# Second norm of a decoder layer: which engine multiplies, scales and rounds its tiles

**Profiler page.** The page is one execution under the profiler, slowest core; times in us unless marked ns, Lnnn a source line. Parts: engine busy times, 40 slices in busy tenths (PEclk is TensorE's granted clock), DMA queues, the critical chain, the costliest instruction groups (busy, mean ns, idle before and its releaser), DMA issues.

```text
span 521.3 us, 9832 instructions; the slowest of 8 cores (518.2 to 521.3 us)
## 1 busy us (share of the span) xinstructions
PE 471.5 (90%) x3890; PEld 431.8 (83%) x3890; DVE 382.2 (73%) x636; ACT 256.6 (49%) x484; POOL 161.7 (31%) x122
## 2 busy tenths in 40 slices
PE   2478799999999999999979939999999999999993
PEld 0164699988998999888869938899999999999992
DVE  0124857699899998982775687876788888888855
ACT  2252686657767664634683234433434343434334
POOL 0001303011001222113151553444363636363502
PEclk9999799999999999979998969999999999999998
DMA  8999936578777777583267615499965555554002
GB/s 217 328 324 302 312 106 179 170 207 247 193 216 212 218 203 203 162 228 97 82 191 226 183 47 150 143 268 254 269 190 183 183 181 184 183 184 138 1 1 81
DMA packets 28061, 97.06 MB, mean 186 GB/s; under 512 B 3312, under 2 KB 4848, under 8 KB 27760
## 3 DMA queue, kind: packets, MB, share of 16 engines
q1 hardware_dynamic: 28016, 96.43, 63.1%
HBM read 95.37 MB, written 1.05 MB: 185 GB/s over the span
## 4 chain that ended last, share of the span: by engine, by line
PE 78%; DVE 8%; ACT 7%; DMA 5%; issue 2%; DVEq 0%; SPq 0%; ACTq 0%
PE ps L530 23%; PE ps L532 21%; PE ps L531 21%; PE ps L559 3%; DMA arena<-in_wk 3%; DVE low L1269 3%; DMA raw<-in_rows 2%; PE ps L635 2%; ACT w_hi L972 2%; PE ps L573 1%; DVE h_lo L1544 1%; PE ps L664 1%; PE ps L747 1%; PE ps L850 1%; ACT wk_hi L1020 1%
## 5 line engine op out<-in xcount | busy, mean ns | idle before, releaser
L530 PE MATMUL ps<-h_hi,w_hi 128*128 128x258 f32 (+1 forms) x576 | 170.1, 295 | 11.4 <-DVE h_lo L1624 8.3
L1269 DVE TENSOR_TENSOR low<-raw,w_hi 128x1024 fp32r<-128x1024 f32 (+1 forms) x99 | 159.9, 1649 | 9.4 <-ACT w_hi L972 9.1
L532 PE MATMUL ps<-h_hi,low 128*128 128x258 f32 (+1 forms) x576 | 166.1, 288 | 0.0
L531 PE MATMUL ps<-h_lo,w_hi 128*128 128x258 f32 (+1 forms) x576 | 166.1, 288 | 0.0
L530 PEld LDWEIGHTS ps<-h_hi,w_hi 128*128 128x128 f32 x576 | 111.3, 193 | 18.2 <-issue 13.6
L532 PEld LDWEIGHTS ps<-h_hi,low 128*128 128x128 f32 x576 | 111.9, 194 | 0.0
L531 PEld LDWEIGHTS ps<-h_lo,w_hi 128*128 128x128 f32 x576 | 111.5, 194 | 0.1
L438 POOL TENSOR_TENSOR low<-raw,w_hi 128x1024 fp32r<-128x1024 f32 x27 | 70.6, 2613 | 119.3 <-ACT w_hi L972 119.3
L972 ACT ACTIVATE w_hi<-raw 128x1024 fp32r<-128x1024 f32 (+1 forms) x104 | 103.4, 1030 | 0.2
L530 PE MATMUL ps<-km_hi,w_hi 128*128 128x256 f32 x288 | 83.3, 289 | 1.8 <-DVE low L1269 1.2
L532 PE MATMUL ps<-km_hi,low 128*128 128x256 f32 x288 | 81.4, 283 | 0.0
(11 more groups left out here) (208 smaller groups left out, 617.1 us busy)
## 6 DMA issues: line engine op xcount, KB each, us to landing
raw<-in_rows SPq DMA_DIRECT2D x48, 512.0 KB, 8.9
raw<-in_wup SPq DMA_DIRECT2D x44, 512.0 KB, 4.8
raw<-in_win SPq DMA_DIRECT2D x24, 512.0 KB, 7.3
raw<-in_wdown SPq DMA_DIRECT2D x22, 512.0 KB, 4.8
raw<-in_xt SPq DMA_DIRECT2D x14, 512.0 KB, 10.5
raw<-in_xp SPq DMA_DIRECT2D x14, 512.0 KB, 5.0
raw<-in_wout SPq DMA_DIRECT2D x8, 512.0 KB, 6.0
resid<-in_xw SPq DMA_DIRECT2D x1, 1152.0 KB, 20.4
```

Source lines behind the costliest of these rows:

```text
L530: mm(dst, wh, xh, start=start, stop=False)
L531: mm(dst, wh, xl, start=False, stop=False)
L532: return mm(dst, wl, xh, start=False, stop=stop)
L1269: V.tensor_tensor(low_of(SLABS[s])[:, 0:n], raw_of(SLABS[s])[:, 0:n], w_hi[SLOT[s]][:, 0:n].bitcast(F32), ALU.subtract).then_inc(sem["lo_d ...
```

**Old kernel.**

- time, median of 2 runs: 530.19 us (523.67 and 536.71)
- profiled execution: 523.03 us
- its span, slowest core: 521.3 us (cores 518.2 to 521.3)
- PE busy: 471.5 us, 90%
- DVE busy: 382.2 us, 73%
- ACT busy: 256.6 us, 49%
- POOL busy: 161.7 us, 31%
- chain that ended last: PE 78%, DVE 8%, ACT 7%, DMA 5%

**Task.**

```python
# mixer sub-layer first: x = x + gt1 * (concat(gla, conv) @ w_out)
h = modulate(rms_norm(x, norm2_g), sh2, sc2)      # h*(1+sc2)+sh2, the part that is changed
z = causal_depthwise_conv(h @ w_up, ffn_dw_w, ffn_dw_b)   # width 3
z_gate, z_val = split(z, 2)
x = x + gt2 * ((silu(z_gate) * z_val) @ w_down)
return rms_norm(x, final_g)
```

**Modification.**

`normed(k)` is the product of `resid` and `rstd_b`, until now done by DVE for k = 0, 2, 4 and by GpSimd for the other five. DVE does all eight now. Scale and shift (`scale2`, `mod`), until now one DVE instruction a tile, become two ScalarE activations: one writes the rounded `h_hi`, one writes `hx` in place; before, ScalarE only copied `hx` to `h_hi`. GpSimd does no product; ahead of the low half of the second value slab it waits for `h2_lo` to reach 7 (it waited for `rstd2` there and then multiplied). DVE's order is new as well.

```diff
--- before.py
+++ after.py
@@ -136,7 +136,6 @@
 SLOT, BEFORE = _placed(SLABS, HI_FOR, NPS)
 
 BY_VECTOR = 6
-X2_POOL = (1, 3, 5, 6, 7)
 TAPS_POOL = 4
 TAP_ORDER = [(_g, _k) for _g in range(4) for _k in range(1, TAPS if _g < 3 else TAPS - TAPS_POOL + 1)]
 TAP_AT = {t: n for n, t in enumerate(TAP_ORDER)}
@@ -210,7 +209,7 @@
     "alr sg_ready u_ready tap first_tap product part qk_in v_in vt_done v_ready low_done state_ready kt_ready sc_ready "
     "o_sq o_scaled oss_ready o_ln o_rstd o_gated o_hi o_lo gate_in gate_ready "
     "mid_added turned_out cent_done cent_sq cent_out var_done gn_ln gn_rstd gn_done gn_silu pin_hi pin_lo pw_out p_hi p_lo "
-    "y_added sq2 sq2_sum ms2_done ln2 rstd2 x2 h2 x2_pool edge h2_hi h2_lo scale2_ready "
+    "y_added sq2 sq2_sum ms2_done ln2 rstd2 x2 h2 edge h2_lo scale2_ready "
     "conv_in conv_mid conv_done silu_done s_prod s_hi s_lo down_done d_added sq3 sq3_sum ms3_done ln3 rstd3 out_ready x3 out_scalar stored"
 ).split()
 
@@ -500,11 +499,7 @@
 
             for s in range(NPS, len(SLABS)):
                 if s == SLAB["val", 0] + 2:
-
-                    pool.wait_ge(sem["rstd2"], 1)
-                    for k in X2_POOL:
-                        nc.gpsimd.tensor_tensor(hx[:, k, EDGE:OUTW], resid[:, k, HALO:W], rstd_b[:, EDGE:OUTW], ALU.mult)\
-                            .then_inc(sem["x2_pool"], 1)
+                    pool.wait_ge(sem["h2_lo"], KD - 1)
                 if HI[s] == "pool":
                     round_hi(s)
                 if LO[s] == "pool":
@@ -1228,8 +1223,10 @@
             act.wait_ge(sem["ms2_done"], 1)
             rstd(rstd_b[:, 0:OUTW], ps[1][:, 0:OUTW], "ln2", "rstd2", 0, 1.0 / D)
             for k in range(KD):
-                act.wait_ge(sem["h2"], k + 1)
-                A(h_hi[:, k, EDGE:OUTW], hx[:, k, EDGE:OUTW], ACT.Copy).then_inc(sem["h2_hi"], 1)
+                act.wait_ge(sem["x2"], k + 1)
+                A(h_hi[:, k, EDGE:OUTW], hx[:, k, EDGE:OUTW], ACT.Identity, scale=scale2[:, k:k + 1], bias=mod[:, 24 + k:25 + k])
+                A(hx[:, k, EDGE:OUTW], hx[:, k, EDGE:OUTW], ACT.Identity, scale=scale2[:, k:k + 1], bias=mod[:, 24 + k:25 + k])\
+                    .then_inc(sem["h2"], 1)
 
             for ht in range(HT):
                 splits(SLAB["val", ht] + 4)
@@ -1592,16 +1589,8 @@
             def normed(k):
                 V.tensor_tensor(hx[:, k, EDGE:OUTW], resid[:, k, HALO:W], rstd_b[:, EDGE:OUTW], ALU.mult).then_inc(sem["x2"], 1)
 
-            def modulated(k):
-                if k in X2_POOL:
-                    dve.wait_ge(sem["x2_pool"], X2_POOL.index(k) + 1)
-                else:
-                    dve.wait_ge(sem["x2"], k // 2 + 1)
-                V.tensor_scalar(hx[:, k, EDGE:OUTW], hx[:, k, EDGE:OUTW], scale2[:, k:k + 1], mod[:, 24 + k:25 + k], ALU.mult, ALU.add)\
-                    .then_inc(sem["h2"], 1)
-
             def modulated_lo(k):
-                dve.wait_ge(sem["h2_hi"], k + 1)
+                dve.wait_ge(sem["h2"], k + 1)
                 V.tensor_tensor(h_lo[:, k, EDGE:OUTW], hx[:, k, EDGE:OUTW], h_hi[:, k, EDGE:OUTW].bitcast(F32), ALU.subtract)\
                     .then_inc(sem["h2_lo"], 1)
 
@@ -1611,27 +1600,23 @@
             normed(0)
             V.tensor_tensor(ends, resid[:, :, W0:HALO], rstd_b[:, 0:EDGE].unsqueeze(1).broadcast_to(each), ALU.mult)\
                 .then_inc(sem["edge"], 1)
-            modulated(0)
+            normed(1)
             dve.wait_ge(sem["edge"], 1)
             V.tensor_tensor(ends, ends, scale_in[:, :].unsqueeze(2).broadcast_to(each), ALU.mult).then_inc(sem["edge"], 1)
-            modulated(1)
+            normed(2)
             dve.wait_ge(sem["edge"], 2)
             V.tensor_tensor(ends, ends, shift_in[:, :].unsqueeze(2).broadcast_to(each), ALU.add).then_inc(sem["edge"], 1)
             modulated_lo(0)
             dve.wait_ge(sem["edge"], 3)
             V.tensor_copy(h_hi[:, :, 0:EDGE], ends).then_inc(sem["edge"], 1)
+            normed(3)
             dve.wait_ge(sem["edge"], 4)
             V.tensor_tensor(h_lo[:, :, 0:EDGE], ends, h_hi[:, :, 0:EDGE].bitcast(F32), ALU.subtract).then_inc(sem["edge"], 1)
-            modulated_lo(1)
-            normed(2)
-            modulated(2)
-            modulated(3)
-            modulated_lo(2)
-            normed(4)
             for k in range(4, KD):
-                modulated(k)
-                modulated_lo(k - 1)
-            modulated_lo(KD - 1)
+                modulated_lo(k - 3)
+                normed(k)
+            for k in range(KD - 3, KD):
+                modulated_lo(k)
 
             for ht in range(HT):
                 splits(SLAB["val", ht] + 3)
```

**After the run.** Faster: a run takes 0.76% less time than it did.

| | before | after |
|---|---|---|
| time, median of all runs | 535.93 us (10 runs) | 533.01 us (11 runs) |
| lowest run | 523.20 us | 518.94 us |
| ratio after to before | | 0.9924, 95% interval 0.9904 to 0.9943 |
| span of core 2 in the profiled execution | 521.3 us | 518.2 us |

All rows are of core 2, whose rows stand above for before. The change is worth 0.76%, 4.0 us of the 523.67 that is the median of the three runs left before (523.20 to 523.74; after, four runs at 518.94 to 519.86), with an interval of 3.0 to 5.0.

The account below looks back on a forecast made before the run. Bound by a serial DVE stretch, slowed by GpSimd, behind TensorE's 8.3 us wait. DVE's 1.7 plus 1.5 us from 301.75, plus 0.24 of issue, start TensorE 3.8 us earlier: 523.0 minus 3.8 is 519.2 us, range 516.5 to 523.5.

Parts of the forecast that it names:

- silence and a DVE list without scale and shift: Before the first up-projection: GpSimd silent and two modulations off DVE, so TensorE starts at 305.2 instead of 309.0, 3.8 us earlier.
- all of it kept to the end: Behind the new start TensorE is busy throughout 340 to 480, so the whole 3.8 us gain lasts: 519.2 us.
- I count from the run of 523: Base of the forecast time: 523.0 us, from which the 3.8 us gain is taken.
- The edge steps: Five small DVE steps on the edge columns ahead of TensorE's release, put at 0.3 us each, 1.5 us together.
- ScalarE's two passes: ScalarE's 0.74 us a tile stays ahead of TensorE, which needs 1.29 us a tile at half clock, 0.73 at full.
- The held slab doesn't bind: GpSimd's delayed slab work, 2.6 us from about 308, is needed only near 315, so it costs nothing.
- late low halves: Rival: held GpSimd work meets DVE's products and first convolution steps at twice their time; gain lost, 524.5 us; no separate chance.
- The clock: TensorE's clock gives nothing more: it fell at 303.6, before the new start too, and returns about 4.4 us after the start.

**Why the change was worth what was forecast and the time itself was missed.**

**Main cause.** The kernel became 0.76% faster (interval 0.57 to 0.96%) mainly because GpSimd no longer works beside DVE while DVE prepares the edge columns that TensorE waits for. DVE's two-operand instructions, casts and scale-and-shift instructions stood still there until GpSimd's running instruction ended: a 16-column cast took 2.24 to 2.31 us and takes 0.17 now. TensorE's wait ahead of the up-projection fell from 8.29 to 3.80 us. With GpSimd's wait for seven low halves alone added to the old kernel, and no work moved, it fell to 5.44 us and the time by 0.47% (ratio 0.9953, interval 0.9933 to 0.9972). The 4.49 us at the start of the up-projection split on core 2 into 2.85 for that wait, 1.48 for GpSimd's five products and the order that DVE then has (5.44 to 3.96; the two were not separated), and 0.16 for scale and shift moved to ScalarE (3.96 to 3.80).

**What the wait is worth at the end is less.** With it alone taken out of the new kernel, TensorE's wait rose to 5.84 us, as GpSimd's slab work then stood in DVE's way at the start. But the last low half, which GpSimd blocks in the new kernel, was free. From the `Exp` that makes `rstd_b` to the end of the core's span it took 217.0 us, against 216.7 in the new kernel, 217.8 in the old kernel with the wait added and 219.8 in the old one. The cores of one execution differ by about 1 us, so the 0.3 us isn't clear of noise. The ratio without the wait, 0.9962, can't be set against 0.9924 either, since the runs of the old kernel that each goes by have medians of 522.49 and 523.67 us.

The Trainium skill, "SBUF — State Buffer", section "Who interferes with whom", says that DVE and GpSimd share a port pair under an exclusive lock, that whoever issues first keeps it for the whole instruction while the other blocks fully, and that DVE's two-input tensor operations and its casts and scalar operations in a two-port mode are the ones concerned. The traces agree: 1.86 us for a 0.43 us product that found a 2.34 us GpSimd subtract under way, ending 0.3 us behind it, and 2.21 us for a 0.42 us subtract.

**The mechanism: right. The size: close, in part by luck.** The prediction said that GpSimd slows DVE in this stretch, and that silence and a DVE list without scale and shift start TensorE 3.8 us earlier, all of it kept to the end: 519.2 of 523.0, a ratio of 0.9927. Measured were 0.9924. But TensorE started 4.49 us earlier, and of these about 3.5 were left at the first result of the up-projection (ScalarE's first read of the gate and value product) and 3.1 at the end of the profiled execution. Two errors, below, nearly cancelled. Set against the runs of the old kernel that were timed with the experiments (median 522.49 us, not 523.67), the same times of the new one would be a ratio of 0.9947, so a match to the third digit says little.

**The level: wrong.** The median of all 11 runs was 533.01 us, outside the range of 516.5 to 523.5. The step that failed is "I count from the run of 523": the profiled execution, near the lower of the two times known (523.67 and 536.71), was taken as the base, where the metric was their median, 530.19, and the range left no room for the upper one. Seven of the 11 runs of the new kernel lay at 531.67 us or above; the four others at 518.94 to 519.86 would have fitted.

**The edge steps: over-sized.** They were put at 0.3 us each, 1.5 us in all; beside a silent GpSimd they last 0.17, and DVE starts its next instruction 0.07 to 0.09 us behind their start, so the five cost about 0.6. Against that, DVE's first low half waited 0.23 us for ScalarE's first two passes, which the sum left out. From DVE's first product to TensorE's start it was 2.76 us, not 3.44, and the start came 4.49 us earlier, not 3.8.

**ScalarE's two passes: under-sized.** They were put at 0.74 us a tile from copies without operands, which take 0.42 us each. With a scale and a bias per partition one takes 0.59 us and the pair 0.98. At a full clock TensorE needs 0.73 us a tile, so the passes stayed ahead of it only while its clock was low; the chain that ended last runs along ScalarE here. The Trainium skill, "ScalarE: Activation LUTs", section "What ACT_TABLE_LOAD costs", puts 93 ns on each such operand and lets neighbours overlap by 93 ns; an estimate from its figures for 256 columns is 585 ns, and 0.49 us from start to start. The trace agrees with both, 0.59 and 0.49.

**"The held slab doesn't bind": wrong.** GpSimd's slab work that waits was checked only against the matmuls that need the slab. But GpSimd is let go by the seventh low half, the eighth is a DVE subtract, and it took 2.21 us in place of 0.42. TensorE then waited 0.15 to 1.16 us for it on cores 0 to 5. With GpSimd held until the eighth, that subtract took 0.42 us and the first result came 10.44 to 11.47 us behind `rstd_b`'s `Exp` instead of 11.83 to 11.87. The prediction did name late low halves as a way to lose the whole gain; it was one low half, and about 1 us with the clock's share.

**The clock: half right.** It did fall before the new start as well, on core 0 by 0.02 us. (In the old kernel it fell at 303.24 and not at 303.6: from 303 to 304 the mean granted clock was 0.62, between 1.00 and 0.50.) That it comes back 4.4 us after the start came from one core. Over the cores it was 3.6 to 4.9 us before and, on cores 0 to 5, 3.4 to 5.7 after. The blocked low half mostly hid this: at whatever moment the clock came back, the first result came 11.83 to 11.87 us behind `Exp`. Together the two took back about 1 us, from 4.49 at the start to 3.5 at the first result, which is 0.66% of the time and within the interval of what was measured, 0.57 to 0.96%, as the 3.1 us at the end are (0.59%). The error on the edge steps and this one nearly cancelled.

**What to carry to other kernels.**

Where one engine's short, dependent instructions are all that TensorE waits for, look at what GpSimd does in the same microseconds before moving work: a wait that puts its long slab instructions behind that stretch gave 2.85 of 4.49 us with nothing moved, and 2.0 of 3.1 us at the end. Let it go by the last instruction of the stretch, not by the last but one, since the remaining one pays for a whole GpSimd instruction. Measure such a wait at the end as well as where it acts: the 2.04 us that this one is worth at TensorE's start were 0.3 us at the end, within the noise. Time variants beside the same runs of the old kernel before their ratios are compared. When the known times of a kernel lie 2.5% apart, as 523.67 and 536.71 did here, forecast the ratio, and take the level from what the metric reports.

**What the runs showed of the hardware.**

- A DVE instruction with two operands, a cast or a scale and shift that finds one of these GpSimd instructions under way ends only with it, and the next DVE instruction can wait again for the GpSimd instruction that follows: before, cast and subtract one after the other (2.24 and 0.97 us, behind a subtract of 2.60 and beside a rounding of 1.04), and without the wait 1.86 and 1.00 us.
- Undisturbed 128 x 16 DVE instructions between larger independent ones start 0.07 to 0.09 us ahead of the next product or low half, at 0.17 us each, even when each depends on the one before it in its own chain. Ahead of a scale and shift it was 0.11 to 0.12 us.
- TensorE's clock, at 1.2 GHz when it started again or 0.1 us later, came back after 2.9 to 5.9 us of back-to-back matmuls, on the cores of the table above, differently on cores that ran the same program in the same execution. On the three cores where it fell only with the start (within 0.1 us of it), it came back after 3.4 to 3.5 us.
